# Output projection as seven block products in 512-column blocks, convolution taken apart, weight sums shared with GpSimd, in a hybrid layer

## The chip, the cores and the metric

The kernel runs on one core of one Trainium2 chip. The metric is device time in microseconds (us) for one execution of the whole layer; lower is better. The number quoted for a kernel is the median of its runs.

## The reference

One layer of a streaming encoder for 256 tokens of width 2048, everything in float32. `q, k, v` and the convolution's inputs `b, c, u` come out of one projection of the normalised input. Attention (8 heads) gives 1024 channels, a gated convolution of width 3 gives the other 1024, and `w_o` (2048 x 2048) maps both back onto the residual `h`. Then follow a mixture of 32 experts and a gate.

```python
proj = rms_norm(h, g_mix) @ w_in                      # 2048 -> 6144
q, k, v, gate_b, gate_c, u = split(proj)
attn_out = diff_attention(q, k, v, ...)               # 1024 channels
z = gate_b * (conv3(gate_c * u) + conv_b)             # 1024 channels
conv_out = rms_norm(z in 8 groups of 128, g_conv)
h = h + concat([attn_out, conv_out]) @ w_o
h = h + hierarchical_moe(rms_norm(h, g_ffn), ...)     # top 2 of 32 experts
h = h + sigmoid(rms_norm(h, g_ple) @ w_ple_gate) * (p @ w_ple_proj)
```

## The kernel before

Every engine has one instruction list written out by hand in `hybrid_layer`; there is no scheduler. Order between engines comes from counting semaphores: an instruction adds to one when it ends (`then_inc`), and another engine's list stops at `wait_ge`. Weights arrive from HBM in units of 1 MB (128 partitions x 2048 floats) issued by SyncE (SP in the profile) into a ring in SBUF; the first five slots of that ring serve the dense weights (`DENSE_RING`), the MoE weights later use sixteen slots, two at a time.

The stages on TensorE, in order:

- **X**, lines 1438 to 1459: q, k, v. A block of 1024 output columns is computed with seven block products in place of eight (a Winograd form of Strassen's scheme): the 256 tokens and the two 128-row halves of a step give a 2 x 2 split of the left operand, two halves of the columns a 2 x 2 split of the weights. The left operand's four sums (`x_s`) and the weights' four sums (`t`) are computed beside it: `t` has three operations for each unit, on VectorE.
- **G**, lines 1502 to 1519: the convolution's projections, six blocks of 512 channels, `b0, c0, u0, b1, c1, u1` (`G_BLOCKS`, line 66), each of four weight units with two steps `k2` in each. Again seven products a step, here with the weights as the stationary operand, two matmuls of 128 columns for a product. `g_right` (line 900) makes a unit's weight sums on VectorE in three operations: one of 1024 elements (line 909) and two of 512 (lines 911 and 913), into one of three buffers (`g_t`, ring slots 12, 13 and 5). `g_merge` (line 915) adds a finished block's products together out of PSUM. Between these steps TensorE runs attention, one head and token half for a unit (`side`, `side_early`, lines 1379 to 1391): scores, transposes of the attention weights, and their product with `v`, for units 0 to 17. In the last four units `o_turn` (line 1393) transposes the attention output, and VectorE evacuates it (`oT_evac`, line 976).
- **W**, lines 1532 to 1579: the output projection `attn || conv @ w_o`. Two halves of 1024 columns (`wo0`, `wo1`), 16 contraction steps each, direct: a matmul has 128 rows of activations as stationary operand and 512 columns of weights as moving one, 128 matmuls of that kind in all. In the first half, after steps 0 to 3, a matmul with a matrix of ones (line 1573) sums the squares of a pair of convolution groups. VectorE's `conv` (line 982) and `conv_norm` (line 998, with a reciprocal of 512 elements) run in this time, and steps 4 to 7 wait for them (`s_z`). Each PSUM bank is added to `h` (line 1050). In the second half `transpose_rows` (line 1291) turns blocks of the new `h`, and `router` (line 1521) multiplies them with the router's weights.
- The tail of W, lines 1584 to 1591: the last four transposes and eight router steps, ScalarE's copy of the logits (lines 657 and 658), and their transposition back (line 1590).
- The routing on VectorE (lines 1069 to 1142), beside the product with `w_ple_proj` on TensorE (line 1614), then the first gather (line 1630).
- **MoE**, lines 1639 to 1739: 16 pairs of experts, 24 weight units a pair (line 1676 for `w1` and `w3`, line 1697 for `w2`).
- **Gate**, lines 1771 to 1794, and the output.

In PSUM, each matmul in float32 shows as two records in the profile, so 128 matmuls read as x256.

GpSimd (POOL) has work only up to the second step of G: the constants, then for each of eight steps the scaling of `xT` by the row norm (line 510) and the four sums `x_s` (lines 514 to 519).

SyncE's list (from line 419) loads all dense units in order, unit `i` once unit `i - 5` has been used, and lays the first 16 MB of MoE weights in between: units 10 and 12 after G, unit 8 once the convolution's squares exist, units 0, 2, 4, 6 and 14 at and after the end of W. From then on (`load_turn`, line 405) a slot is loaded again when TensorE has used it.

```python
nc.vector.tensor_tensor(t[:, :, 0:2, :], rows[:, :, :, 256:512], first, ALU.subtract).then_inc(s_bcu_t, 1)
dve.wait_ge(s_bcu_t, 3 * n + 1)
nc.vector.tensor_tensor(t[:, :, 2, :], rows[:, :, 1, 256:512], t[:, :, 0, :], ALU.subtract).then_inc(s_bcu_t, 1)
dve.wait_ge(s_bcu_t, 3 * n + 2)
nc.vector.tensor_tensor(t[:, :, 3, :], t[:, :, 2, :], rows[:, :, 1, 0:256], ALU.subtract).then_inc(s_bcu_t, 1)
```

These five lines are a unit's weight sums; products 5 and 7 need the first, product 6 the second, product 4 the third.

Of the kernel before, what the change touches and what calls it, by code (L numbers as in the profile page):

```python
# [25 lines left out]
P = 128  # L26
# [39 lines left out]
G_BLOCKS = ("b0", "c0", "u0", "b1", "c1", "u1")  # L66
X_UNITS = 24
G_UNITS = 24

# [22 lines left out]
def hybrid_layer(nc, a, out):  # L92
    with ExitStack() as ctx:
# [37 lines left out]
        hsq = sb("hsq", [P, T, 2])  # L131
# [18 lines left out]
        oT = ring[:, 6, :].rearrange("p (k s) -> p k s", k=HEADS)  # L150
# [61 lines left out]
        s_dense = sem("s_dense")  # L212
# [7 lines left out]
        s_bcu = sem("s_bcu")  # L220
        s_bcu_p = sem("s_bcu_p")
        s_bcu_t = sem("s_bcu_t")
        s_bcu_s = sem("s_bcu_s")
        s_bcu_p1 = sem("s_bcu_p1")
        s_bcu_c = sem("s_bcu_c")
# [17 lines left out]
        s_cu = sem("s_cu")  # L243
        s_zsq = sem("s_zsq")
# [5 lines left out]
        s_h = sem("s_h")  # L250
# [21 lines left out]
        def tp_bank(n, b):  # L272

            return (b, b % 3, 5 if b == 1 else 7)[n]
# [8 lines left out]
        base = {"wo0": 0, "wo1": 7 + 4}  # L283
        DENSE_END = 2 * (7 + 4)
# [40 lines left out]
        def g_unit_used(eng, n):  # L325

            if n % 4 < 3:
                eng.wait_ge(s_bcu, 3 * (n // 4) + n % 4 + 1)
            else:
                eng.wait_ge(s_bcu_p, 7 * (n // 4) + 7)  # L330
# [4 lines left out]

        def bank_ended(blk, p):

            return 7 * blk + min(ENDS.index(p) // 2 * 2 + 2, 7)

        def unit_done(name, k):  # L340

            return base[name] + k + 1

        def bank_done(name, b):
            return base[name] + 7 + b + 1

# [3 lines left out]
        dense_units += [(w, k) for w in ("wo0", "wo1") for k in range(8)]  # L350
        dense_at = {u: i for i, u in enumerate(dense_units)}

        def dense_used(eng, i):
# [3 lines left out]
            elif name in G_BLOCKS:  # L357
                g_unit_used(eng, i - X_UNITS)
            else:
                eng.wait_ge(s_dense, unit_done(name, k) if k < 7 else bank_done(name, 3))  # L360
# [7 lines left out]
        def dense_source(name, k):  # L368
# [4 lines left out]
            return a["wo"][int(name[2]), k]  # L373
# [21 lines left out]
        def _(sp):  # L395
# [25 lines left out]
            for i, (name, k) in enumerate(dense_units):  # L421
# [10 lines left out]
                if i == X_UNITS + G_UNITS + DENSE_RING - 1:  # L432
                    sp.wait_ge(s_bcu_p, 7 * len(G_BLOCKS))
                    sp.wait_ge(s_bcu_c, 4 * len(G_BLOCKS))
                    for u in (10, 12):
                        load_moe(0, u, moe_in)
                if i == X_UNITS + G_UNITS + DENSE_RING + 5:
                    sp.wait_ge(s_zsq, 4)
                    load_moe(0, 8, moe_in)
            for u in (0, 2, 4, 6, 14):  # L440
                if u < DENSE_RING:
                    i = max(j for j in range(len(dense_units)) if j % DENSE_RING in (u, u + 1))
                    dense_used(sp, i)
                elif u < RING_OWN:
# [1415 lines left out]
```

## Time and profile before

| what | value |
|---|---|
| time, median of 3 runs | 1504.7 us (1504.03 to 1505.03) |
| the profiled execution, its own time | 1504.69 us |
| its span in the profile | 1503.0 us |
| TensorE busy | 1472.0 us, 98% of the span |
| VectorE busy | 520.3 us, 35% |
| ScalarE busy | 198.0 us, 13% |
| GpSimd busy | 46.4 us, 3% |
| chain that ended last | TensorE 89%, DMA 9%, VectorE 1%, issue 1% |

The span is the time from the first to the last instruction that the profiler saw; the time is what the device took, 1.7 us more. "Busy" is the share in which an engine worked at all, an average over stages. The chain is followed back from the last instruction to what released it each time, so it says which engine or transfer the end hung on. In rows of the trace, PE is TensorE, PEld its weight loads, DVE VectorE, ACT ScalarE, POOL GpSimd, and SPq the DMA issues of SyncE's list.

### The profile page before, as it was taken

To read this page: it belongs to the slowest core of one execution; us is meant where nothing else is said; L and a number is where in the kernel's file an instruction comes from. 1 tells how busy PE (TensorE), PEld (TensorE's weight loads), DVE (VectorE), ACT (ScalarE), POOL (GpSimd) and SP (SyncE) were. 2 spreads that over 40 slices of the span, in tenths; PEclk is the share of its full clock that TensorE was granted. 3 is DMA by queue.
4 is the path that set the end of the run, shared out by engine and by line. 5 is a ranking of instruction groups with operands and counts; after the bars stand their busy time and mean duration, and the time that the engine had idled before them with its cause. 6 is when DMAs were issued, how large, how long until landed. Compare 5 with 4: busy or idle time off the path is not lost.

```text
span 1503.0 us, 21498 instructions
## 1 busy us (share of the span) xinstructions
PE 1472.0 (98%) x8994; PEld 883.8 (59%) x8994; DVE 520.3 (35%) x912; ACT 198.0 (13%) x369; POOL 46.4 (3%) x59
## 2 busy tenths in 40 slices
PE   7999999999999999999999998999999999998998
PEld 3444899984446565665665664655655655654443
DVE  7668777775013022022012012012012111111774
ACT  2110211100013001011011011011011011010310
POOL 0008300000000000000000000000000000000000
PEclk9999999999999999999999999999999999999999
DMA  9565334555527999999999999999999999999630
GB/s 361 175 211 203 149 141 143 215 200 200 220 78 289 428 427 428 428 428 430 428 429 428 429 429 426 428 426 429 428 428 429 427 430 428 427 426 424 263 140 28
DMA packets 44223, 499.15 MB, mean 332 GB/s; under 512 B 4840, under 2 KB 7048, under 8 KB 8840
## 3 DMA queue, kind: packets, MB, share of 16 engines
q1 hardware_dynamic: 41184, 492.85, 79.2%
q10 hardware_dynamic: 2984, 5.52, 1.4%
q8 instruction: 40, 0.66, 0.2%
q14 instruction: 15, 0.12, 0.0%
HBM read 494.68 MB, written 3.67 MB: 332 GB/s over the span
## 4 chain that ended last, share of the span: by engine, by line
PE 89%; DMA 9%; DVE 1%; issue 1%; ACT 0%; SPq 0%; DVEq 0%; ACTq 0%
PE ps L1676 23%; PE ps L1697 15%; PE ps L1498 10%; PE ps L1436 10%; PE ps L1630 8%; PE ps L1550 7%; PE ps L1769 6%; PE ps L1658 6%; DMA xa<-in_moe 4%; DMA ring<-in_moe 4%; PE ps L1359 1%; PE ps L1305 0%; PE ps L1686 0%; DMA ring<-in_w_qkv 0%; PE ps L1375 0%
## 5 line engine op out<-in xcount | busy, mean ns | idle before, releaser
L1676 PE MATMUL ps<-ring,xa 128*64 128x256 f32 x3584 | 394.9, 381 | 5.3 <-DMA ring<-in_moe 4.8
L1676 PEld LDWEIGHTS ps<-ring,xa 128*64 128x64 f32 x3584 | 255.5, 137 | 138.9 <-DMA ring<-in_moe 7.8
L1697 PE MATMUL ps<-ring,work 128*64 128x512 f32 x896 | 196.2, 594 | 1.5 <-DMA ring<-in_moe 1.0
L1205 DVE TENSOR_TENSOR h<-ps,h 128x512 f32<-128x512 f32 x128 | 88.5, 692 | 248.2 <-PE ps L1658 248.2
L1198 DVE TENSOR_TENSOR work<-ps,work 128x256 f32<-128x256 f32 x32 | 13.6, 425 | 428.3 <-PE ps L1676 428.3
L1697 PEld LDWEIGHTS ps<-ring,work 128*64 128x64 f32 x896 | 63.1, 137 | 122.5 <-issue 118.1
L1630 PE MATMUL ps<-work,xn 128*128 128x128 f32 x1024 | 120.9, 276 | 0.0
L1630 PEld LDWEIGHTS ps<-work,xn 128*128 128x128 f32 x1024 | 116.8, 192 | 6.2 <-issue 6.2
L1658 PE MATMUL ps<-bias,work 128*128 128x512 f32 x256 | 114.8, 599 | 0.0
L1550 PE MATMUL ps<-ring 128*128 128x512 f32 x256 | 111.9, 593 | 0.0
L1498 PE MATMUL ps<-ring 128*128 128x128 f32 x768 | 95.2, 275 | 0.0
L1498 PEld LDWEIGHTS ps<-ring 128*128 128x128 f32 x768 | 90.4, 192 | 0.0
L1436 PE MATMUL ps<-ring 128*128 128x512 f32 x192 | 87.8, 598 | 0.0
L1658 PEld LDWEIGHTS ps<-bias,work 128*128 128x128 f32 x256 | 47.1, 190 | 66.7 <-issue 66.7
L1550 PEld LDWEIGHTS ps<-ring 128*128 128x128 f32 x256 | 48.1, 190 | 58.7 <-issue 58.7
L1498 PE MATMUL ps<-xa,ring 128*128 128x128 f32 x576 | 78.5, 275 | 0.0
L1436 PE MATMUL ps<-ring,xa 128*128 128x512 f32 x144 | 69.5, 607 | 7.5 <-DMA ring<-in_w_qkv 7.5
L1166 DVE TENSOR_TENSOR xa<-ps,cols 128x512 f32<-128x512 f32 x64 | 44.3, 692 | 87.0 <-PE ps L1630 87.0
L1498 PEld LDWEIGHTS ps<-xa,ring 128*128 128x128 f32 x576 | 71.4, 192 | 1.1 <-issue 0.5
L694 ACT ACTIVATE bias<-ps 128x512 f32<-128x512 f32 x64 | 38.2, 597 | 246.6 <-PE ps L1697 246.6
L1436 PEld LDWEIGHTS ps<-ring 128*128 128x128 f32 x192 | 37.1, 193 | 47.2 <-issue 44.3
L1676 PE MATMUL ps<-xa 128*64 128x256 f32 x512 | 58.1, 379 | 2.1 <-DMA xa<-in_moe 2.1
(245 smaller groups left out, 1000.8 us busy)
## 6 DMA issues: line engine op xcount, KB each, us to landing
ring<-in_moe SPq DMA_DIRECT2D x168, 2048.0 KB, 25.2
xa<-in_moe SPq DMA_DIRECT2D x24, 2048.0 KB, 28.3
ring<-in_w_qkv SPq DMA_DIRECT2D x24, 1024.0 KB, 7.2
ring<-in_w_bcu SPq DMA_DIRECT2D x24, 1024.0 KB, 4.8
ring<-in_wo SPq DMA_DIRECT2D x16, 1024.0 KB, 4.8
ring<-in_gate SPq DMA_DIRECT2D x16, 1024.0 KB, 18.9
xa<-in_xT SPq DMA_DIRECT2D x4, 512.0 KB, 8.4
h<-in_x SPq DMA_DIRECT2D x2, 1024.0 KB, 10.7
```

The lines of the kernel that those rows point to most:

```text
L694: nc.scalar.activation(y[:, c * 512:(c + 1) * 512], ps[:, 4 + c, :], ACT.Copy).then_inc(s["y"], 1)
L1166: nc.vector.tensor_tensor(xg[:, 4 * m:4 * m + 4, :], ps[:, m % 2, :].rearrange("p (k s) -> p k s", k=4), gain, ALU.mult).then_inc(s["xg"], 1)
L1205: nc.vector.tensor_tensor(hb, ps[:, (c + 2) % 4, :], hb, ALU.add).then_inc(s["add"], 1)
L1359: m = nc.tensor.matmul(ps[:, 6 + b, c * nk:(c + 1) * nk], att_q[:, c, hd, t * P:(t + 1) * P], att_k[:, hd, 0:nk], start=True, stop=True)
L1436: return nc.tensor.matmul(ps[:, x_bank[blk][p], :], left, right, start=(k2 == 0), stop=(k2 == 7))
L1498: m = nc.tensor.matmul(ps[:, g_bank(blk, p), c0:c0 + P], w[:, g * P:(g + 1) * P], x, start=(k2 == 0 and j % 2 == 0 and g == 0), stop=(k2 = ...
L1550: return nc.tensor.matmul(ps[:, 4 * half + 2 * t + n, :], lhs, rows[:, kk, n * 512:(n + 1) * 512], start=(k == 0), stop=(k == KT - 1))
L1630: m = nc.tensor.matmul(ps[:, m4 % 2, kk * P:(kk + 1) * P], xn[:, t, k * P:(k + 1) * P], sel[:, t, :], start=(t == 0), stop=(t == T - 1))
L1658: nc.tensor.matmul(ps[:, (n + 2) % 4, :], selwT[:, t * P:(t + 1) * P], y[:, c * 512:(c + 1) * 512], start=True, stop=True).then_inc(s["sca ...
L1676: m = nc.tensor.matmul(ps[SLOTS * half:SLOTS * (half + 1), 2 + 2 * e + w, 0:SUB], xg[:, k, SLOTS * e:SLOTS * (e + 1)], rows[:, kk, SUB * h ...
L1697: m = nc.tensor.matmul(ps[SLOTS * e:SLOTS * (e + 1), 4 + c, :], hidT[:, e, k % 2, SLOTS * (k // 2):SLOTS * (k // 2 + 1)], rows[e][:, k, :] ...
L1769: return nc.tensor.matmul(ps[:, gate_bank[half][p], :], left, right, start=(k2 == 0), stop=(k2 == 7))
```

## The change

**W in seven products.** `w_o` is laid out in four blocks of 512 columns (`w0` to `w3`), four units each, like the blocks of G, and each block is computed with seven products a step. Activations are the stationary operand, 256 weight columns the moving one: 4 blocks x 8 steps x 7 products = 224 matmuls of 256 columns in place of 128 of 512. The left operand's sums `oz_s` come from GpSimd for steps 0 to 5 (`oz_sums`) and from VectorE for steps 6 and 7 (`z_sums`). `h_merge` adds the products and `h` together in eleven VectorE operations for a block, in place of the two adds of 512 columns. A block's row blocks are transposed and routed during the next block; the last two blocks remain for the tail.

**b's second half last.** G's blocks run as `b0, c0, u0, c1, u1, b1`, so the convolution's input is complete one block earlier.

**Convolution taken apart.** `conv` is now only the three taps; the product with `gate_b` is `conv_gate`; the squares move to ScalarE (`z_square`). `conv` for the first two pairs runs on VectorE in units 12 and 13 of G, for the others in units 20 and 21, the first `conv_norm` in unit 22. The first two sums of squares move on TensorE from W to unit 20 of G.

**Weight sums shared.** From unit 3 of G on (`POOL_FROM`), and for all 16 units of W, the second and third weight sum run on GpSimd; VectorE keeps the first.

**Loads.** Of the MoE units, only unit 10 is loaded early, after G; 0 when its slot's last dense unit is used; 2, 4, 6, 12 when W's products have ended, 8 when the last merge has, and 14 as before.

The core of the diff, by place:

```diff
-G_BLOCKS = ("b0", "c0", "u0", "b1", "c1", "u1")
+G_BLOCKS = ("b0", "c0", "u0", "c1", "u1", "b1")
+W_BLOCKS = ("w0", "w1", "w2", "w3")
+POOL_FROM = 3
...
+        ozT = ring[:, 6:8, :].rearrange("p a n -> p (a n)").rearrange("p (k s) -> p k s", k=KT)
+        oz_s = xa[:, (KT + HEADS) * S:].rearrange("p (j b s) -> p j b s", j=4, b=8)
...
                 if i == X_UNITS + G_UNITS + DENSE_RING - 1:
-                    for u in (10, 12):
-                        load_moe(0, u, moe_in)
-                if i == X_UNITS + G_UNITS + DENSE_RING + 5:
-                    sp.wait_ge(s_zsq, 4)
-                    load_moe(0, 8, moe_in)
-            for u in (0, 2, 4, 6, 14):
+                    load_moe(0, 10, moe_in)
+            for u in (0, 2, 4, 6, 12, 8, 14):
...
GpSimd
+            def oz_sums(b):
+                pool.wait_ge(*((s_oT, b + 1) if b < 4 else (s_z, b - 3)))
+                nc.gpsimd.tensor_tensor(oz_s[:, 0, b, :], a21, a22, ALU.add).then_inc(s_oz_s, 1)
+                nc.gpsimd.tensor_tensor(oz_s[:, 2, b, :], a11, a21, ALU.subtract).then_inc(s_oz_s, 1)
+                nc.gpsimd.tensor_tensor(oz_s[:, 1, b, :], oz_s[:, 0, b, :], a11, ALU.subtract).then_inc(s_oz_s, 1)
+                nc.gpsimd.tensor_tensor(oz_s[:, 3, b, :], a12, oz_s[:, 1, b, :], ALU.subtract).then_inc(s_oz_s, 1)
+            for n in range(POOL_FROM, G_UNITS + W_UNITS):
+                g_sum_ready(pool, n, 1)
+                nc.gpsimd.tensor_tensor(t[:, :, 2, :], rows[:, :, 1, 256:512], t[:, :, 0, :], ALU.subtract).then_inc(s_blk_t2, 1)
+                g_sum_ready(pool, n, 2)
+                nc.gpsimd.tensor_tensor(t[:, :, 3, :], t[:, :, 2, :], rows[:, :, 1, 0:256], ALU.subtract).then_inc(s_blk_t2, 1)
+                for b in {23: (0,), 24: (1,), 25: (2, 4, 3), 26: (5,)}.get(n, ()):
+                    oz_sums(b)
...
ScalarE
+            def z_square(m):
+                act.wait_ge(s_z_b, m + 1)
+                nc.scalar.activation(zsq[:, m % 2, :].rearrange("p (g s) -> p g s", g=2), z[:, 2 * m:2 * m + 2, :], ACT.Square)
+            for w in range(4):
+                g_first(len(G_BLOCKS) + w)
+                if w == 3:
+                    xT_evac(1, R_FFN, 7)
                 for t in range(T):
+                    h_square(w, t)
+                if w < 3:
+                    xT_evac(1, R_FFN, 2 * w + 1)
             row_norm(1)
...
VectorE, g_right and the loop over G's units u
+                nc.vector.tensor_tensor(t[:, :, 0:2, :], rows[:, :, :, 256:512], first, ALU.subtract).then_inc(s_blk_t, 1)
+                if n >= POOL_FROM:
+                    return
...
+                if u == G_UNITS - 1:
+                    conv_gate(2)
+                    conv_gate(3)
+                g_right(u + 3)
                 if u < UNITS:
                     weights(u)
+                if u in (12, 13):
+                    conv(u - 12)
+                    conv_gate(u - 12)
                 if u in (OT_UNIT, OT_UNIT + 1):
-                    conv(u - OT_UNIT)
+                    conv(u - OT_UNIT + 2)
+                if u == OT_UNIT + 2:
+                    conv_norm(0)
...
VectorE, after that loop
+            conv_norm(1)
+            conv_norm(2)
+            z_sums(6)
+            g_right(G_UNITS + 3)
+            conv_norm(3)
+            z_sums(7)
+            g_right(G_UNITS + 4)
+            g_right(G_UNITS + 5)
+            for n in range(3, W_UNITS):
+                if n % 4 == 3:
+                    h_merge(n // 4)
+                if n > 4 and n % 4 == 2:
+                    xT_evac(1, R_FFN, 2 * (n // 4) - 2)
+                if n + 3 < W_UNITS:
+                    g_right(G_UNITS + n + 3)
...
VectorE, h_merge
+                link(nc.vector.tensor_tensor(u[1], product(6), u[0], ALU.add))
+                link(nc.vector.tensor_tensor(uh[0], rows(0, 0), u[0], ALU.add))
+                nc.vector.tensor_tensor(rows(0, 0), product(2), uh[0], ALU.add).then_inc(s_blk_c, 1)
+                link(nc.vector.tensor_tensor(u[2], product(7), u[1], ALU.add))
+                link(nc.vector.tensor_tensor(uh[1], rows(1, 1), u[2], ALU.add))
+                link(nc.vector.tensor_tensor(uh[3], rows(1, 0), u[2], ALU.add))
+                link(nc.vector.tensor_tensor(u[3], product(5), u[1], ALU.add))
+                nc.vector.tensor_tensor(rows(1, 1), product(5), uh[1], ALU.add).then_inc(s_blk_c, 1)
+                link(nc.vector.tensor_tensor(uh[2], rows(0, 1), u[3], ALU.add))
+                nc.vector.tensor_tensor(rows(0, 1), product(3), uh[2], ALU.add).then_inc(s_blk_c, 1)
+                nc.vector.tensor_tensor(rows(1, 0), uh[3], product(4), ALU.subtract).then_inc(s_blk_c, 1)
...
TensorE
+            def w_product(p, w, k2):
+                if w == 0 and p in (1, 2, 4):
+                    pe.wait_ge(*((s_oT, k2 + 1) if k2 < 4 else (s_z, k2 - 3)))
+                elif w == 0 and k2 < 6:
+                    pe.wait_ge(s_oz_s, 4 * OZ_ORDER.index(k2) + 4)
+                elif w == 0:
+                    pe.wait_ge(s_z_s, 4 * (k2 - 6) + 4)
+                if p in (5, 7, 6, 4):
+                    g_sum_ready(pe, 4 * blk + k2 // 2, {5: 1, 7: 1, 6: 2, 4: 3}[p])
+                if k2 == 0 and j % 2 == 0:
+                    g_bank_free(blk, j // 2)
+                left, right = g_operands(p, blk, k2, ozT, oz_s)
+                return nc.tensor.matmul(ps[:, g_bank(blk, p), c0:c0 + 256], left, right, start=(k2 == 0 and j % 2 == 0),
+                                        stop=(k2 == 7), skip_group_check=True)
```

The order in which a step's seven products run is 1, 2, 3, 5, 7, 6, 4 within a block, and 1, 6, 2, 7, 5, 3, 4 (`ENDS`) in a block's first and last step; two products share a PSUM bank. `g_bank_free` waits until the merges of an earlier block have read a bank: in the second block of W, product 5 waits for the first of `h_merge`'s counted additions in the first block, product 4 for the second.

How the change moves instructions on three engines at the passage from G to W:

On TensorE before, W follows G's last transposes (line 1399); a row of x8 is one step of eight matmuls of 512 columns.

```order
L1399 MATMUL ps<-ident,xn 128x128 x4
L1550 MATMUL ps<-ring 128x512 x8
L1573 MATMUL ps<-work,ones 128x512
L1550 MATMUL ps<-ring 128x512 x8
L1573 MATMUL ps<-work,ones 128x512
L1550 MATMUL ps<-ring 128x512 x8
```

On TensorE now, the same place; `ring` alone is a product with the plain activations, `ring,xa` one with their sums.

```order
L1520 MATMUL ps<-ident,xn 128x128 x4
L1670 MATMUL ps<-ring 128x256
L1670 MATMUL ps<-ring,xa 128x256
L1670 MATMUL ps<-ring 128x256
L1670 MATMUL ps<-ring,xa 128x256 x3
L1670 MATMUL ps<-ring 128x256 x3
L1670 MATMUL ps<-ring,xa 128x256 x4
L1670 MATMUL ps<-ring 128x256
L1512 MATMUL ps<-work,ones 128x512
```

Steps of seven matmuls of 256 columns take the place of steps of eight of 512, and only two of the four products with the ones remain in W.

On VectorE now, from the evacuation of the last attention transposes (line 1040) to the first block's merge (line 1134); line 1060 is `conv_gate`, 967 the first weight sum, 1064 and 1066 `conv_norm`, 1111 to 1116 `z_sums`.

```order
L1040 TENSOR_SCALAR ring<-ps,gsub 128x512
L1060 TENSOR_TENSOR ring<-ring 128x512 x2
L967 TENSOR_TENSOR ring<-ring 128x2x512
L1064 RECIPROCAL work<-work 128x512
L1066 SCALAR_TENSOR_TENSOR ring<-ring,cols,work 128x256 x2
L1064 RECIPROCAL work<-work 128x512
L1066 SCALAR_TENSOR_TENSOR ring<-ring,cols,work 128x256 x2
...
L967 TENSOR_TENSOR ring<-ring 128x2x512
L1064 RECIPROCAL work<-work 128x512
L1066 SCALAR_TENSOR_TENSOR ring<-ring,cols,work 128x256 x2
...
L967 TENSOR_TENSOR ring<-ring 128x2x512 x2
L1134 TENSOR_TENSOR ring<-ps,ring 128x256
```

The weight sums of W's units now stand in one list with the convolution's normalisation, and the first merge comes behind all of it.

On GpSimd now, from the weight sums of unit 25 to those of unit 26, where before there was nothing; 545 to 550 are one step's `oz_sums` (steps 2, 4 and 3 stand here one after the other), 555 and 557 the second and third weight sum.

```order
L555 TENSOR_TENSOR ring<-ring 128x2x256
L557 TENSOR_TENSOR ring<-ring 128x2x256
L545 TENSOR_TENSOR xa<-ring 128x128
L546 TENSOR_TENSOR xa<-ring 128x128
L548 TENSOR_TENSOR xa<-xa,ring 128x128
L550 TENSOR_TENSOR xa<-ring,xa 128x128
...
L555 TENSOR_TENSOR ring<-ring 128x2x256
L557 TENSOR_TENSOR ring<-ring 128x2x256
```

Between two units' weight sums stand up to twelve small additions, each step's behind a wait of its own.

## Rows read from the trace of the kernel before

**Rows 1.** Windows: length, busy us by engine (PE, PEld, DVE, ACT, POOL), clock, DMA share, GB/s.

```profile
160.00:330.00 170.00, 170.00 (x1496) 168.78 (x1495) 130.87 (x278) 26.00 (x90) 11.41 (x12) 1.00 0.46 168
330.00:447.40 117.40, 117.40 (x298) 52.26 (x298) 33.71 (x42) 7.87 (x14) 0.00 (x0) 1.00 0.47 179
490.00:1100.00 610.00, 604.44 (x4317) 358.36 (x4314) 102.54 (x166) 70.61 (x117) 0.00 (x0) 0.99 1.01 428
```

**Rows 2.** Chain of waits over the whole span; start us, us, what: two late transfers.

```profile
1156.71 33.15 DMA xa<-in_moe
...
1347.09 30.31 DMA ring<-in_moe
```

**Rows 3.** Chain of waits, 300 to 480 us: end of G, W, its tail, routing, MoE.

```profile
323.40 6.25 PE ps L1498 x56
...
330.09 6.87 PE ps L1550 x16
336.96 0.86 PE ps L1573 x2
...
424.11 0.44 PE ps L1305 x4
...
431.42 0.99 PE ps L1527 x8
...
447.53 2.09 PE ps L1305 x16
...
452.41 0.45 PE ps L1590 x2
...
475.59 4.46 PE ps L1676 x39
```

**Rows 4.** Chain of waits over the whole span, in G: attention scores, 256 columns.

```profile
172.74 0.86 PE ps L1359 x4
```

**Rows 5.** Groups of the page: count | busy us, mean ns | idle before; G on TensorE.

```profile
L1498 PE MATMUL ps<-ring 128*128 128x128 f32 x768 | 95.2, 275 | 0.0
L1498 PEld LDWEIGHTS ps<-ring 128*128 128x128 f32 x768 | 90.4, 192 | 0.0
```

**Rows 6.** SyncE's timeline: start us, us, MoE loads at the end of W and after.

```profile
431.45 17.39 SPq L400 DMA_DIRECT2D ring<-in_moe  x4
...
479.40 21.02 SPq L400 DMA_DIRECT2D ring<-in_moe  x7
```

**Rows 7.** VectorE's groups, 150 to 480 us: count | busy us, mean ns | idle before.

```profile
L909 DVE TENSOR_TENSOR ring<-ring 128x1024 f32<-128x1024 f32 x23 | 28.8, 1251 | 6.7 <-PE ps L1498 6.7
L911 DVE TENSOR_TENSOR ring<-ring 128x512 f32<-128x512 f32 x24 | 17.4, 726 | 0.8
...
L1000 DVE RECIPROCAL work<-work 128x512 f32<-128x512 f32 x4 | 13.4, 3351 | 6.2 <-ACT work L639 6.2
...
L979 DVE TENSOR_SCALAR ring<-ps,gsub 128x512 f32<-128x512 f32 x4 | 3.0, 748 | 3.1 <-PE ps L1399 3.1
...
L1002 DVE SCALAR_TENSOR_TENSOR ring<-ring,cols,work 128x256 f32<-128x256 f32 x8 | 3.5, 482 | 0.1
...
L931 DVE TENSOR_TENSOR ring<-ps,ring 128x256 f32<-128x256 f32 x6 | 2.5, 425 | 1.4 <-PE ps L1498 1.2
```

**Rows 8.** ScalarE's timeline at W's tail: a square of 1024 elements.

```profile
449.80 1.05 ACT L649 ACTIVATE work<-h 128x1024 f32<-128x1024 f32 x1
```

**Rows 9.** Timeline, 116 to 142 us: GpSimd's additions beside VectorE's weight sums.

```profile
118.35 1.48 POOL L514 TENSOR_TENSOR ring<-xa 128x128 f32<-128x128 f32 x1
...
129.49 2.83 POOL L510 TENSOR_TENSOR xa<-xa,x_rstd 128x256 f32<-128x256 f32 x2
...
130.00 1.74 DVE L779 TENSOR_TENSOR ring<-ring 128x1024 f32<-128x1024 f32 x1
...
134.54 0.46 POOL L519 TENSOR_TENSOR ring<-xa,ring 128x128 f32<-128x128 f32 x1
...
140.53 1.41 POOL L510 TENSOR_TENSOR xa<-xa,x_rstd 128x256 f32<-128x256 f32 x2 [0.52 <-PE ps L1436]
```

## Prediction before the run

> **What bounds the kernel now.** I read the windows first, for who is busy in which stage, then the chain of waits, for what the end hangs on, then the groups of the engines that the change loads. In G and in W TensorE is busy without a gap, 170.0 of 170.0 us and 117.4 of 117.4; VectorE has 130.9 us in G but 33.7 in W, and GpSimd 11.4 [rows 1]. G's matmuls show no idle time before them [rows 5]. So up to the MoE the time is TensorE's, and an instruction taken from it there is time saved.
>
> In the MoE the DMA moves 428 GB/s at a share of 1.01 [rows 1], and the chain's last pairs hang on transfers, 33.15 us from 1156.71 and 30.31 us from 1347.09 [rows 2]. That stage ends when its 403 MB have arrived. Its steady transfers begin at 479.40 us, with the first reloaded slot, 3.8 us after its first product at 475.59 [rows 3, 6], and nothing behind that point is edited. So whatever moves the 475.59 moves the end by as much, provided that the first 16 MB are in place by then. The whole question is that one start.
>
> **The sum, against the profiled execution's own 1504.69 us** (which is the median of the runs, 1504.7). A measurement of this kernel can tell about 0.2%, 3 us, from no change.
>
> *W's products.* From 330.09 to the first transposes of the tail at 447.53 TensorE took 117.44 us [rows 3]: 256 records of 512 columns at 6.87 / 16 = 0.429 us, four products with the ones at 0.86, four groups of transposes at 0.44, eight router steps, four in 0.99. Now there are 4 x 8 x 7 = 224 matmuls of 256 columns, 448 records. No sustained run of 256 columns with full stationary operands is in the trace; the nearest are four scores in 0.86 us, 0.215 each [rows 4]. From below, half of 0.429 is also 0.215; from above, twice the 128-column record, 6.25 / 56 = 0.112, is 0.223 [rows 3]. I take 0.215, the row of that size: 96.3 us (96.2 to 100.0). A weight load for each record is no obstacle: G's last 192 ns and stand behind records at a pace of 112 ns [rows 3, 5]. With two products with the ones left (1.72), six groups of transposes (2.64) and twelve router steps (2.97), W is 103.6 us: **13.8 saved**.
>
> *Moved into G.* Two products with the ones, **1.7 back**. Nothing else in G changes for TensorE. Its attention waits on VectorE, which gets `conv` for two pairs in units 12 and 13 but loses 21 x 2 weight sums of 0.72, 30 us [rows 7]; I cost that at nothing. If VectorE were late there, the transposes of the attention weights in those two units would wait, by 2 or 3 us.
>
> *The tail.* Before, 4.9 us from 447.53 to 452.41 [rows 3]. Half the transposes and routers are gone (-2.0), but the list behind the last product is longer: five additions of 0.425 on VectorE [rows 7], then one evacuation and two squares on ScalarE ahead of the logits' copies, where a square of 1024 took 1.05 [rows 8]. I take **0.7 back**, between 0.5 gained and 1.5 lost.
>
> *The new wait.* VectorE's list is the tight one. Let B be the end of G. Row by row [rows 7]: the evacuation of the third group of attention output can start one unit (6.69 us [rows 3]) before B; 0.75, a first weight sum of 1.25 and `conv_norm` (3.35 + 2 x 0.48 = 4.31) end at about B. Then G's last merge (7 x 0.425), 0.75, two gates of 0.73, and 1.25: B + 6.3. Two `conv_norm`: 14.9. Four left sums at about 0.3 each (estimated from 0.425 for 256 elements): 16.1. Weight sum, `conv_norm`, left sums: 22.9. Two weight sums: 25.4. The first eight operations of `h_merge`: **B + 28.8**. TensorE without waits reaches product 4 of w1's first step after two ones and 62 products: 1.72 + 62 x 0.430 = **B + 28.4**. That product needs exactly that addition. The two meet within half a microsecond, with VectorE undisturbed.
>
> It will be disturbed. A weight sum of 1024 elements takes 1.25 us in the mean [rows 7] and took 1.74 beside GpSimd [rows 9], some 40% more. Of the list behind B, about 13 us read two operands from SBUF; stretched throughout, that is 5.2 us, and GpSimd is active about half of the time and not always against such an operation. So the wait lies between 0.4 and 6 us; I take **2.3**, nearer to the lower end because the reciprocals, a third of the list, read one operand. It falls on products 6, 5 and 4 of w1's first step and the last steps of w0; waiting TensorE has only W behind it. In the later blocks a merge (11 x 0.425) and four weight sums make 10 us of 24, so it does not come back.
>
> *GpSimd.* A pair of 256-element additions took 1.41 us undisturbed and 2.83 beside VectorE, a 128-element one 0.46 and 1.48 [rows 9]. By the step from 128 to 256 (0.25 us) a sum of 512 is about 1.2 us undisturbed and, doubled like the pair, 2.8 disturbed. Between B - 5 (sums of unit 25) and product 6 of unit 28 at B + 26.2 it has eight sums and four steps of left sums; a step's four, at 0.46 doubled likewise, take 3.7 us, the four steps 14.7. I take 1.7 us a sum, nearer to the undisturbed end as VectorE's reciprocals and reads of PSUM leave it alone: 8 x 1.7 + 14.7 = 28.3 of 31.2, so it costs nothing. That cover is gone from 2.1 us a sum on.
>
> The trace has GpSimd at twice its time beside VectorE, and VectorE stretched [rows 9]. The Trainium skill speaks against this share of the change: GPSIMD Engine Reference, Engine selection, sends elementwise work on a tile to VectorE, with GpSimd about half as fast for two inputs, and its Specifications have both share the SBUF interface when a VectorE instruction has two SBUF inputs. By its figure (4497 ns for 2048 elements) a sum of 512 would be about 1.1 us, an estimate, which leaves the sum here as it is.
>
> *Loads.* MoE units 12 and 8 (2 MB each) now come after W. Behind W's last product stand five loads and unit 14; 2.1 MB at 428 GB/s is 4.9 us, 29.4 in all. From W's end to the first reload there were 31.9 us (447.53 to 479.40 [rows 3, 6]), now 0.7 more. It fits with 3 us to spare: nothing.
>
> Total: 13.8 - 1.7 - 0.7 - 2.3 = 9.1 us earlier. **1495.6 us.**
>
> **Rivals.**
>
> *No wait at the seam, or a long one.* The ends above give 1492.4 (13.9 - 1.7 + 0.5 - 0.4 saved) and, with the wait at 6 us, 1499.3; with 0.223 us a record as well, 1503.
>
> *GpSimd becomes the bound; slower.* From 2.1 us a sum it holds unit 28 up, from 3.0 us each later unit of W too, since a unit is 14 products, 6.0 us, on TensorE and has two sums. At 3.1 us it is 8 x 3.1 + 14.7 - 31.2 = 8.3 late at unit 28 and 0.2 in each of twelve units, 10.7, against 11.4 saved without waits: there the change turns. At 3.5: 11.5 + 12 = 23.5 late, 1504.7 - 11.4 + 23.5 = **1517 us**. For it: the longest 128-element addition, 1.48, times four is 5.9. Against: scaled from the 256-element pair it is 2.8 at most, and both were taken while VectorE ran weight sums without a pause. This is what the Trainium skill's selection rule (GPSIMD Engine Reference, Engine selection) would lead to.
>
> *The transfers eat it.* If the loads moved behind W ran late, the DMA's steady stretch would begin later than 3.8 us after the first product. Two loads, 9.8 us, less the 3 to spare: 1495.6 + 6.6 = **1502 us**, within 0.2% of no change. For it: the MoE ends on the DMA [rows 2]. Against: the count above.
>
> **Chances.** The forecast with its unknown ends (1492 to 1500): 0.75. GpSimd or VectorE late by more, 1500 to 1503: 0.12, most of it still faster. Transfers: 0.05. GpSimd as the bound: 0.08. That gives faster by over 0.2% 0.86, within 0.2% 0.06, slower 0.08. The range 1492 to 1502 takes the first two cases and leaves out the rest.
>
> **What would show it.** Right: W's first product to the tail's transposes near 106 us with 448 records at 0.215; TensorE's waits of 1 to 4 us at the end of w0 and in w1's first step, put down to VectorE or GpSimd, none in w2 and w3; GpSimd's sums of 512 at 1.2 to 2 us; the MoE's first product near 466.5 and the last pairs on transfers as before. Wrong: records above 0.22; waits of GpSimd in G or in every unit of W; a steady DMA stretch that starts more than 5 us after the first MoE product.

## The result and the profile after

The changed kernel takes **1500.34 us** (1499.51 to 1501.22, 12 runs), the kernel before in the same session 1503.73 us (1503.07 to 1505.03, 12 runs): a ratio of 0.9975, 95% interval 0.9968 to 0.9982. It is faster by 3.4 us. The forecast was 9.1 us faster, so the sign holds and more than half of the gain is missing. 1500.34 lies within the range that was given.

The windows of the changed kernel, in the columns of [rows 1]:

```profile
160.00:330.00 170.00, 165.92 (x1431) 162.21 (x1431) 141.94 (x241) 26.85 (x92) 70.33 (x63) 1.00 0.44 161
330.00:447.40 117.40, 113.87 (x574) 96.67 (x574) 65.09 (x97) 14.70 (x37) 48.13 (x47) 1.00 0.46 166
490.00:1100.00 610.00, 603.81 (x4274) 363.56 (x4270) 103.23 (x167) 72.35 (x118) 0.00 (x0) 0.99 1.01 428
```

The first row is the surprise. TensorE, which had no gap in G, has 4.1 us of them, and VectorE, which was to become freer there, has 11 us more to do (141.9 against 130.9). The MoE's row is as it was. What TensorE waited for, from the weight loads' side (PEld) and the products' (PE), 158 to 340 us; columns: what waited and for what, us in total, times, longest:

```profile
PEld ps L1475 <- DVE work L1025: 3.3, 4, 1.3
PE ps L1475 <- DVE work L1025: 2.4, 4, 1.1
PEld ps L1483 <- DVE work L1016: 2.3, 3, 0.9
PE ps L1483 <- DVE work L1016: 1.7, 3, 0.8
```

Both are attention's: the transposes of its weights (L1475) wait for the weights (L1025), and the products with v (L1483) wait for the copy of those transposes (L1016). By the weight loads' idle time these waits are 3.3 + 2.3 = 5.6 us, which is nearer to what G lost (5.9 us, below) than the products' 4.1. The later waits, in the view of TensorE's waits from 0 to 480 us:

```profile
PE ps L1707 <- ACT work L718: 1.6, 1, 1.6
PE ps L1413 <- DVE h L1143: 1.0, 1, 1.0
PE ps L1670 <- DVE h L1141: 0.8, 1, 0.8
```

L1670 is W's products: the seam between w0 and w1 costs 0.8 us. L1413 and L1707 are the tail's transposes of h and of the logits. The chain of waits, 300 to 480 us, against [rows 3]:

```profile
329.66 6.25 PE ps L1621 x56
336.35 6.05 PE ps L1670 x28
...
447.24 0.45 PE ps L1707 x2
...
470.43 9.64 PE ps L1793 x87
```

W's first product stands at 336.35 (330.09 before), 28 of its records take 6.05 us, 0.216 each, and the MoE's first product, **T0** from here on, at 470.43 (475.59). On the chain over the whole span the last pair still hangs on a transfer, 5.2 us earlier than in [rows 2]; SyncE's first reload stands 3.8 us behind T0, as it did in [rows 6]:

```profile
1341.87 30.31 DMA ring<-in_moe
```

```profile
474.24 21.02 SPq L422 DMA_DIRECT2D ring<-in_moe  x7
```

T0 is 5.2 us earlier in the profiled execution and the runs only 3.4. The stretch ahead of G, which the change doesn't touch, explains it: the first product of G starts at other times in other executions (158.3 to 160.0 us over the eleven profiles taken here). The timelines of before and of the changed kernel:

```profile
159.62 0.61 PE L1498 MATMUL ps<-xa,ring 128*128 128x128 f32 x4
```

```profile
158.26 0.61 PE L1621 MATMUL ps<-xa,ring 128*128 128x128 f32 x4
```

So the measure to use is a stage's own length. From these rows to the timeline's first product of W (329.93 and 336.19), **G took 170.31 us before and takes 177.93 now**, 7.62 more. With W and the tail below, that makes 3.8 us gained, which fits the runs.

Why VectorE has more to do with 42 sums fewer is read from its groups, 100 to 330 us (columns as in [rows 7]):

```profile
L967 DVE TENSOR_TENSOR ring<-ring 128x1024 f32<-128x1024 f32 x25 | 31.4, 1257 | 9.6 <-PE ps L1621 9.6
L1023 DVE TENSOR_TENSOR inv_sum<-inv_sum,lam 128x1 f32<-128x1 f32 x16 | 19.0, 1187 | 0.6
L1024 DVE TENSOR_SCALAR work<-work,inv_sum 128x256 f32<-128x256 f32 x8 | 11.5, 1443 | 0.3
L1024 DVE TENSOR_SCALAR work<-work,inv_sum 128x128 f32<-128x128 f32 x8 | 10.1, 1262 | 0.3
```

and, for the kernel before, the same operations:

```profile
L962 DVE TENSOR_TENSOR inv_sum<-inv_sum,lam 128x1 f32<-128x1 f32 x16 | 2.6, 163 | 0.6
L963 DVE TENSOR_SCALAR work<-work,inv_sum 128x256 f32<-128x256 f32 x8 | 2.8, 353 | 0.3
L963 DVE TENSOR_SCALAR work<-work,inv_sum 128x128 f32<-128x128 f32 x8 | 2.6, 322 | 0.3
```

The large sum that stayed with VectorE (L967) is as long as it was. But a multiplication of **one** element in each partition takes 1187 ns where it took 163, and the scaling behind it 1443 and 1262 where it took 353 and 322. That is 16 x 1.02 + 8 x 1.09 + 8 x 0.94 = 32.6 us, more than the 42 x 0.726 = 30.5 us that the sharing took off. Most of the other 9 us is the convolution, of which four pairs stand in this window where two did: its taps take 11.6 us in place of 3.8, and its first products 3.3 in place of 1.6. The timeline of one unit shows what stands beside them (start us, us, engine):

```profile
250.05 1.22 DVE L967 TENSOR_TENSOR ring<-ring 128x1024 f32<-128x1024 f32 x1
...
251.18 0.16 DVE L1022 RECIPROCAL inv_sum<-exp_sum 128x2 f32<-128x2 f32 x1
...
251.35 1.27 POOL L555 TENSOR_TENSOR ring<-ring 128x512 f32<-128x512 f32 x1 [7.38 <-DVE ring L967]
251.38 1.25 DVE L1023 TENSOR_TENSOR inv_sum<-inv_sum,lam 128x1 f32<-128x1 f32 x1
252.66 1.45 DVE L1024 TENSOR_SCALAR work<-work,inv_sum 128x256 f32<-128x256 f32 x1
252.69 1.27 POOL L557 TENSOR_TENSOR ring<-ring 128x512 f32<-128x512 f32 x1
...
254.15 0.48 DVE L1025 SCALAR_TENSOR_TENSOR work<-work,inv_sum 128x256 f32<-128x256 f32 x1
...
254.68 0.20 PEld L1475 LDWEIGHTS ps<-ident,work 128*128 128x128 f32 x2 [0.83 <-DVE work L1025]
```

The large sum's end releases GpSimd, whose first sum begins just as VectorE reaches the multiplication. The multiplication ends with that sum, the scaling just after the next one. Each stands for a whole GpSimd instruction. The starts lie too close together to show which engine went first: the multiplication's row begins 0.03 us behind its sum's, the scaling's 0.03 us ahead. That both stood is read from their lengths. GpSimd's own sums, which the forecast watched, are short (groups, 150 to 470 us):

```profile
L555 POOL TENSOR_TENSOR ring<-ring 128x512 f32<-128x512 f32 x37 | 48.2, 1302 | 141.5 <-DVE ring L967 141.5
L557 POOL TENSOR_TENSOR ring<-ring 128x512 f32<-128x512 f32 x37 | 48.0, 1297 | 2.9
```

### The profile page after: what moved, and what is told of

Read it like the earlier page. It is cut to its first block, busy times and chain, and to the rows that moved or that the text cites. A ratio compares the mean times of both kernels' runs of the same rounds, so it can differ in the third digit from the quotient of the medians.

```text
span 1497.8 us, 22090 instructions
## 1 busy us (share of the span) xinstructions
PE 1461.8 (98%) x9186; PEld 928.3 (62%) x9186; DVE 561.4 (37%) x926; ACT 202.5 (14%) x385; POOL 154.8 (10%) x157
## 4 chain that ended last, share of the span: by engine, by line
PE 87%; DMA 7%; DVE 4%; issue 1%; ACT 0%; SPq 0%; DVEq 0%; ACTq 0%
PE ps L1793 25%; PE ps L1814 15%; PE ps L1557 10%; PE ps L1747 8%; PE ps L1621 8%; PE ps L1775 7%; PE ps L1670 6%; PE ps L1886 6%; DMA ring<-in_moe 4%; DMA xa<-in_moe 2%; DVE work L1024 1%; DVE inv_sum L1023 1%; PE ps L1467 0%; DVE ring L967 0%; PE ps L1413 0%
## 5 line engine op out<-in xcount | busy, mean ns | idle before, releaser
L1793 PEld LDWEIGHTS ps<-ring,xa 128*64 128x64 f32 x3584 | 262.9, 138 | 132.8 <-DMA ring<-in_moe 6.0
L1621 PEld LDWEIGHTS ps<-ring 128*128 128x128 f32 x768 | 90.4, 192 | 0.0
L1557 PE MATMUL ps<-ring 128*128 128x512 f32 x192 | 86.6, 592 | 0.0
L1557 PEld LDWEIGHTS ps<-ring 128*128 128x128 f32 x192 | 36.6, 190 | 46.2 <-issue 43.1
L967 DVE TENSOR_TENSOR ring<-ring 128x1024 f32<-128x1024 f32 x40 | 50.9, 1276 | 37.2 <-PE ps L1670 27.6
L555 POOL TENSOR_TENSOR ring<-ring 128x512 f32<-128x512 f32 x37 | 48.2, 1302 | 141.5 <-DVE ring L967 141.5
L1670 PE MATMUL ps<-ring,xa 128*128 128x256 f32 x256 | 61.3, 379 | 0.0
```

Source lines behind the costliest of these rows:

```text
L555: nc.gpsimd.tensor_tensor(t[:, :, 2, :], rows[:, :, 1, 256:512], t[:, :, 0, :], ALU.subtract).then_inc(s_blk_t2, 1)
L1557: return nc.tensor.matmul(ps[:, x_bank[blk][p], :], left, right, start=(k2 == 0), stop=(k2 == 7))
L1621: m = nc.tensor.matmul(ps[:, g_bank(blk, p), c0:c0 + P], w[:, g * P:(g + 1) * P], x, start=(k2 == 0 and j % 2 == 0 and g == 0), stop=(k2 = ...
L1670: return nc.tensor.matmul(ps[:, g_bank(blk, p), c0:c0 + 256], left, right, start=(k2 == 0 and j % 2 == 0), stop=(k2 == 7), skip_group_chec ...
L1793: m = nc.tensor.matmul(ps[SLOTS * half:SLOTS * (half + 1), 2 + 2 * e + w, 0:SUB], xg[:, k, SLOTS * e:SLOTS * (e + 1)], rows[:, kk, SUB * h ...
```

## Experiments

**The theory.** Some VectorE operations, when they come together with a GpSimd sum or just behind its start, stand until that sum is over. In G that takes 2 us a unit from VectorE, so it can no longer fit `conv` of two pairs into units 12 and 13 (3.7 us each with its gate), and TensorE waits for attention's weights. **Rivals:** A, `conv` alone is too much there; B, the sharing alone is the cost, wherever `conv` stands; C, G is longer for another reason. Each kernel is the changed one with the edit shown. G's length and T0 are taken from the timelines, as above; 172.02 would be 170.31 and the two products with the ones.

| kernel | median us | ratio to before, 95% interval | G us | T0 us |
|---|---|---|---|---|
| control, unchanged | 1500.23 | 0.9974 (0.9963 to 0.9984) | 177.92 | 470.9 |
| conv late | 1497.29 | 0.9953 (0.9940 to 0.9967) | 174.55 | 468.0 |
| weights first | 1498.80 | 0.9962 (0.9948 to 0.9975) | 176.14 | 469.5 |
| sharing in W only | 1496.61 | 0.9947 (0.9933 to 0.9960) | 173.88 | 467.8 |
| conv late, weights first | 1495.38 | 0.9942 (0.9928 to 0.9955) | 172.79 | 467.9 |
| W only, conv late | 1495.03 | 0.9939 (0.9925 to 0.9952) | 172.02 | 466.2 |
| no sharing | 1501.89 | 0.9988 (0.9979 to 0.9998) | 173.86 | 472.8 |
| W only, conv late, logits | 1494.50 | 0.9937 (0.9924 to 0.9951) | 172.02 | 465.2 |
| GpSimd's sums halved | 1496.79 | 0.9950 (0.9937 to 0.9964) | 174.58 | 466.8 |

**The control.**

> The changed kernel once more, so that the others stand beside it on one chip. Theory (VectorE's list is too full in units 8 to 15 of G, since two small operations of each unit's attention wait for a whole GpSimd sum and two pairs of conv stand there too): TensorE's waits on attention in G add to about 4 us again, lines 1475 and 1483, and the MoE's first product comes near 470.4. Rival (a chance of one execution): the waits are gone, and the median is nearer to the forecast, 1495 to 1497.

Measured: 1500.23 us, G 177.92. In these two executions G's length repeats to 0.01 us.

**conv late.**

```diff
-                if u in (12, 13):
-                    conv(u - 12)
-                    conv_gate(u - 12)
+                if u in (16, 17):
+                    conv(u - 16)
+                    conv_gate(u - 16)
```

> conv and conv_gate of the first two pairs in units 16 and 17, behind the last attention, instead of 12 and 13; nothing else. Theory (both together): the waits in G fall from 4.1 us to about 1, those of units 8 to 11 remain, time 3 us below the changed kernel. Rival A (conv alone was at fault): waits 0, time 4 us below. Rival B (the sharing alone was at fault): waits stay at 3 us or more, time the same within 1 us. W is the same in all three.

Measured: 1497.29 us, G 3.4 us shorter. Attention's last weights are made in unit 15, so from unit 16 on TensorE has no such wait. The two operations are as long as before (1188 and 1448 ns), and some of the wait stays:

```profile
PE ps L1475 <- DVE work L1025: 1.0, 2, 0.7
PE ps L1483 <- DVE work L1016: 0.3, 1, 0.3
```

So the sharing alone already makes VectorE late (2.5 us of G), and `conv` more so: against A alone.

**weights first.** The attention's four operations go ahead of the next unit's large sum, so that GpSimd's sums start behind them.

```diff
-                g_right(u + 3)
                 if u < UNITS:
                     weights(u)
+                g_right(u + 3)
```

> In VectorE's list a unit's attention weights now come ahead of its first weight sum, so that GpSimd's sums start behind the small operations; conv stays in units 12 and 13. Theory: the one-element product falls from 1.19 us to about 0.2 and the scaling from 1.4 to about 0.4, 2 us a unit, and the waits in G from 4.1 to between 0.5 and 2 (conv still stands there); time 2 to 3.5 us below the changed kernel. Rival A (conv alone): the two operations may get short, but the waits stay near 4 us. Rival C (the two operations are long for another reason than GpSimd's sums, as a scalar read): they stay at 1.2 and 1.4.

Measured: 1498.80 us, 1.4 us below the control where the theory gave 2 to 3.5; G 1.8 us shorter. One wait of 2.0 us (of the products with v, for L1016) stays, in the `conv` units. At its end and behind it, from 274 to 280 us, the granted clock was 0.72 in the mean, part of it at 1.2 GHz, where the changed kernel's was 1.00, at 2.4 GHz. By that share the clock makes up 1.7 us of this G (an estimate, 0.28 x 6 us), so the edit itself took off more than the 1.8. The runs scatter from 1496.86 to 1500.82, and how much the edit is worth alone stays open. VectorE's groups and a unit of the timeline of this kernel:

```profile
L1024 DVE TENSOR_SCALAR work<-work,inv_sum 128x256 f32<-128x256 f32 x8 | 2.8, 354 | 0.3
L1023 DVE TENSOR_TENSOR inv_sum<-inv_sum,lam 128x1 f32<-128x1 f32 x16 | 2.7, 169 | 0.5
```

```profile
253.35 1.27 POOL L555 TENSOR_TENSOR ring<-ring 128x512 f32<-128x512 f32 x1 [7.14 <-DVE ring L967]
254.30 0.42 DVE L1008 TENSOR_TENSOR work<-ps,bias 128x256 f32<-128x256 f32 x1 [1.03 <-PE ps L1467]
254.69 1.27 POOL L557 TENSOR_TENSOR ring<-ring 128x512 f32<-128x512 f32 x1
254.76 0.42 DVE L1010 TENSOR_REDUCE neg_max<-work 128x2 f32<-128x256 f32 x1
255.09 0.41 DVE L1016 COPY work<-ps 128x256 f32<-128x256 f32 x1
...
255.43 0.68 DVE L957 SCALAR_TENSOR_TENSOR sq_junk<-xn 128x128 f32<-128x128 f32 x1
```

The same operations with the same operands are short again because GpSimd's sums start later. What now runs beside those sums, an addition with one operand in PSUM, a maximum with one operand, a copy out of PSUM, keeps its time. Only the square (L957, two reads of SBUF) ends just behind the sum, 0.68 us where it takes 0.28 without. So both the kind of operation and the order decide. What is gained on the small operations is paid in part elsewhere: the convolution's taps (L1052, two reads of SBUF) now meet more of the sums and take 947 ns in the mean, 724 in the changed kernel and 484 before, which fits the wait that stays in the `conv` units.

**Sharing in W only.** GpSimd takes sums from unit 24 on, VectorE all of G's.

```diff
-POOL_FROM = 3
+POOL_FROM = 24
...
+            oz_sums(0)
...
             for n in range(POOL_FROM, G_UNITS + W_UNITS):
-                for b in {23: (0,), 24: (1,), 25: (2, 4, 3), 26: (5,)}.get(n, ()):
+                for b in {24: (1,), 25: (2, 4, 3), 26: (5,)}.get(n, ()):
```

> GpSimd takes the second and third weight sum only from unit 24 on, W's units; in G VectorE makes all three again; conv stays in units 12 and 13. Theory: the two small operations are short again (0.16 and 0.35 us), VectorE's own sums cost 1.45 a unit in their place, and the waits in G are 0.5 to 3 us, near unit 13; time between 1 and 3.5 us below the changed kernel. Rival B (the sharing alone): waits 0. Rival A (conv alone): waits of 4 us or more, since VectorE has more to do than in the changed kernel.

Measured: 1496.61 us, 3.6 us below the control, just past the theory's 3.5; G 4.0 us shorter, with `conv` still in units 12 and 13. VectorE is busy for 139.4 us between 160 and 330 us with 42 sums more, against 141.9: in G the sharing relieved nothing. 1.9 us of G stay, `conv`'s own part. That is against B alone.

**conv late and weights first.** Both edits shown above.

> Both edits at once: the convolution of the first two pairs in units 16 and 17, and the attention's weights ahead of the next weight unit's large sum. Theory (the 4.1 us that TensorE waited for VectorE in G is the convolution in units 12 and 13 on a VectorE that the GpSimd sums slow by some 2 us a unit): the convolution alone gave back 2.9 us, and what was left were 1.3 us of waits in G; with the short inv_sum operations those go too, so no wait of TensorE for VectorE of over 0.3 us between 160 and 330 us, MoE's first product near 466.9, time 1496.2 us. Rival (the first edit had already taken all that VectorE costs, the rest is TensorE's own): 1497.3 us, as with the convolution alone.

Measured: 1495.38 us, 0.8 below the theory and 1.9 below the rival; no wait of attention for VectorE is left in G. G is still 0.77 us longer than 172.02: the two scalings of the attention output (L1035), beside a GpSimd sum, take 2.26 us each, 1.22 where GpSimd has no sums in G; the merge behind them (L990) is late, and G's own products wait for the bank that it frees (0.2 us; their weight loads stand idle for 0.34 and 0.28). T0, 467.9, is 1.0 later than forecast: in this one execution the granted clock of 443 to 455 us, the tail and the routing, was 0.86 in the mean, part of it at 1.2 GHz, where the changed kernel's was 1.00, at 2.4 GHz.

**W only, conv late.** The edit of sharing in W only with that of conv late.

> GpSimd shares the weight sums in the output projection alone (from unit 24), and the convolution of the first two pairs stands in units 16 and 17. Theory: with the sums off GpSimd in G and the convolution in units 12 and 13 there were still 1.1 us of waits, which are the convolution's 30 per cent of the loss without the lock; they go, time 1495.6 us, T0 near 466.8. Rival (without GpSimd's sums the place of the convolution costs nothing, and the 1.1 us are of another cause): 1496.6 us.

Measured: 1495.03 us, 0.6 below the theory. G is 172.02 us, and its window (columns as in [rows 1]) has no gap on TensorE:

```profile
160.00:330.00 170.00, 170.00 (x1484) 167.83 (x1482) 141.14 (x286) 28.43 (x94) 22.31 (x24) 1.00 0.47 168
```

172.02 less 170.31 is 1.71, two products with the ones. All that G lost beside those is accounted for by VectorE's two burdens, so C falls. Each alone costs less: the sharing 2.5 us of G (in conv late), `conv` 1.9 (in sharing in W only); both together 5.9. That fits an engine with some room left, where the first delay costs less than the next (argued, not tried by itself).

**No sharing.** POOL_FROM = 40, and GpSimd's left sums stand in a loop of their own.

```diff
-POOL_FROM = 3
+POOL_FROM = 40
...
+            for b in (0, 1, 2, 4, 3, 5):
+                oz_sums(b)
```

> No weight sum on GpSimd at all, VectorE makes all three of each unit in G and in W; the convolution stays in units 12 and 13. Theory: in G this is the kernel that shares in W alone (waits of 1.1 us); in W VectorE has 32 more sums of 0.72 us, 23 us in some 106 us in which it was busy for about a third, so W lengthens by under 1 us (a wait at the seam at most): 1496.6 to 1497.6 us, and sharing is worth nothing to TensorE anywhere. Rival (VectorE's list at the seam between the first and the second block of W is the tight place, and the sharing pays there): TensorE waits 2 to 4 us more at the seam, 1499 to 1501 us.

Measured: 1501.89 us; the theory failed, and the rival (1499 to 1501) is the nearer one. G is that of sharing in W only (173.86 and 173.88), but the runs are 5.3 us longer. The two longest of TensorE's waits between 331 and 372 us, and VectorE's timeline at the seam:

```profile
PE ps L1672 <- DVE ring L1068: 1.5, 1, 1.5
PE ps L1672 <- DVE h L1143: 1.1, 1, 1.1
```

```profile
354.00 3.34 DVE L1066 RECIPROCAL work<-work 128x512 f32<-128x512 f32 x1
357.38 0.88 DVE L1068 SCALAR_TENSOR_TENSOR ring<-ring,cols,work 128x256 f32<-128x256 f32 x2
```

VectorE runs without a gap from 329.89 to 368 us, and L1068's z arrives at 358.3 where TensorE wants it 1.5 us earlier. A stage average (79.9 us of 117.4) hid a list that is full at its start. So the sharing is worth 5 us in W, and costs in G. Of the 5 us some 1.7 (an estimate, 0.21 x 8 us) are a lower clock right behind these waits: from 358 to 366 us it was 0.79 in the mean, part of it at 1.2 GHz, and 1.00 in sharing in W only.

**Logits ahead of the root.** W only, conv late, and on ScalarE:

```diff
-            row_norm(1)
             act.wait_ge(s_logT_zero, 1)
             ...
             nc.scalar.activation(logT[64:100, :], ps[64:100, 6, 0:S], ACT.Copy).then_inc(s_logT, 1)
+            row_norm(1)
```

> As the kernel that shares in W alone with the convolution in units 16 and 17, and ScalarE copies the two halves of the logits ahead of the root of the row sums. Theory: the tail's wait of 1.6 us of the logits' transposes for ScalarE falls by 0.3 to 0.5 us, as the two copies no longer stand behind the root (0.29 us and its wait of 0.23), time 0.4 us under the kernel without this edit, 1495.2 us. Rival (the row scale that the root gives is wanted as early by VectorE): no change, 1495.6 us.

Measured: 1494.50 us. The transposes of the logits wait 1.0 us in place of 1.6, and the tail from the transposes of h is 3.7 us in place of 4.3; between its times and those without this edit (1494.05 to 1494.85 and 1494.03 to 1495.70) the runs can't tell. It has the lowest median, below the kernel before, and its interval of the ratio doesn't touch the changed kernel's.

**GpSimd's sums halved.** If an operation stands for a whole GpSimd instruction, shorter instructions must shorten it.

```diff
-                nc.gpsimd.tensor_tensor(t[:, :, 2, :], rows[:, :, 1, 256:512], t[:, :, 0, :], ALU.subtract).then_inc(s_blk_t2, 1)
+                for r in range(2):
+                    nc.gpsimd.tensor_tensor(t[:, r, 2, :], rows[:, r, 1, 256:512], t[:, r, 0, :], ALU.subtract).then_inc(s_blk_t2, 1)
```

and the second sum likewise, with the count that waits for them doubled.

> Each of GpSimd's sums as two instructions of 256 elements in place of one of 512; nothing else changed (convolution in units 12 and 13, GpSimd's sums from unit 3). From the sums of 512 (1.30 us) and of 128 (0.49 to 0.71) a half takes about 0.8 us. Theory (a VectorE operation of this kind stands for the whole of the GpSimd instruction that came just before it): the multiplication of inv_sum falls from 1187 ns to 650 to 850, the scaled weights of 256 from 1443 to 950 to 1150, those of 128 from 1262 to about 1000; VectorE gets some 0.8 us a unit back, TensorE's wait in G falls from 4.1 us to about 2.5, time near 1498.7 us. Rival (both engines slow each other in proportion as long as GpSimd is active, which it now is for longer): the two operations keep 1.2 and 1.4 us or get longer, other operations of VectorE get longer too, and the wait stays at 4 us or grows, 1500.2 us or more.

Measured: 1496.79 us, G 174.58. GpSimd's and VectorE's groups:

```profile
L556 POOL TENSOR_TENSOR ring<-ring 128x256 f32<-128x256 f32 x74 | 55.0, 764 | 123.5 <-DVE ring L969 123.5
```

```profile
L1025 DVE TENSOR_TENSOR inv_sum<-inv_sum,lam 128x1 f32<-128x1 f32 x16 | 10.9, 679 | 0.6
L1027 DVE SCALAR_TENSOR_TENSOR work<-work,inv_sum 128x256 f32<-128x256 f32 x8 | 7.2, 900 | 0.3
...
L1026 DVE TENSOR_SCALAR work<-work,inv_sum 128x256 f32<-128x256 f32 x8 | 6.3, 784 | 0.3
```

The one-element multiplication falls with the instruction that it stands behind, from 1187 to 679 ns, although GpSimd is now active for longer (81.3 us against 70.3 in G's window): slowing in proportion to GpSimd's activity is out. Two things were not foreseen. The scaling of 256 fell further than the theory's 950 to 1150, to 784, and a third operation (L1027, 485 ns before) now stands behind the third half. The three together are 2.36 us where they were 3.12. The time is 1.9 us below what the theory gave, as G is 3.3 us shorter in place of the 1.6 forecast: 0.76 us a unit given back of some 2 takes more than half of G's loss away, which fits an engine with some room left (argued, as above).

## Why the prediction was wrong: its steps one by one

- **"Nothing else in G changes for TensorE … I cost that at nothing."** This step failed. Measured: 177.93 - 170.31 - 1.71 = **5.9 us**, and the mechanism was in none of the rivals; the case "GpSimd or VectorE late by more" holds the measured time, but its numbers (1499.3, 1503) are those of the seam. The step subtracted 30 us of sums from VectorE's list and took every other row of the list over unchanged. The disturbance was known ([rows 9]), but was priced as a stretch "some 40% more", in proportion to a size, and only at the seam. A wait is not in proportion: a one-element operation paid 1.02 us, the scaling of 256 elements 1.09. The trace of before had no small operation that stood so (163 ns in the mean of all 16), since GpSimd was active for 11.4 of G's 170 us [rows 1]; pricing the two VectorE operations that follow a unit's large sum at a whole sum each, the prediction's own 1.2 us, would have given 1.9 us a unit more than their 0.16 and 0.35. The note that a late VectorE would cost "2 or 3 us" named the place and stayed outside the sum.
- **W's products, 103.6 us, and the seam's wait, 2.3.** Together 105.9, measured 336.35 to 442.01, 105.7. The split was off: the wait was 0.8, and the records (0.216 for 0.215) with the rest of W took 1.2 more. That the two errors cancel is luck. The place of the wait was right: the product reached at B + 28.4 by the count waited until 29.3.
- **Moved into G, 1.7.** 1.72 in one row of the chain, `314.56 1.72 PE ps L1512 x4`, which holds the four halves of the two products.
- **The tail, 0.7 back.** 442.01 to 447.24 is 5.23 us against 4.88: 0.35 back, half of what was forecast.
- **GpSimd, 1.7 us a sum, costs nothing.** 1.30 us. No wait of TensorE for it stands in the changed kernel's trace, so the rival in which it becomes the bound has no support. No sharing at all shows what it is worth in W.
- **Loads, nothing.** The reload stands 3.8 us behind T0 as before, and the last transfer moved as T0 did. The rival on transfers falls.

The sum corrected by these rows: 11.77 (W and its wait) - 1.71 - 5.91 - 0.35 = 3.8 us, and the runs have 3.4. That the time lies in the range all the same is luck: the range's room was worked out for a long wait at the seam and for longer records, and G's loss fell into it. The count with G whole is borne out as well: conv late and W only is 9.3 us below its before (1495.03 against 1504.29), where the steps other than the failed one gave 9.1.

The rows themselves show the order deciding: 1187 ns where a GpSimd sum starts with the operation, 169 where the sum starts after it. The Trainium skill states this as a rule: "SBUF — State Buffer", section "SBUF: two separate sides", has VectorE and GpSimd share one pair of ports, which is locked for a whole instruction by the one that starts first when the VectorE operation has two operands in SBUF or runs in a two-port mode, and the other stands still. The trace agrees, for the one-element product with two operands, for the scaling (no run shows which mode it ran in), and in that the maximum, the copy out of PSUM and the addition with PSUM kept 0.41 to 0.42 us.

## What to carry to other kernels

Work moved to GpSimd is not free for VectorE: price each VectorE operation of the kinds that stood here (two operands in SBUF, and the scaling) that can start while a GpSimd instruction runs at what is left of that instruction, however small the operation is, and put short ones that others wait for ahead of the operation that releases GpSimd. Share only where the list is full (here the first 30 us of W, which the stage's average doesn't show). Measure a change by a stage's own length when the stretch ahead of it scatters.

## What was not expected of the hardware

- A VectorE product of 128x1 took 1187 ns beside a GpSimd sum of 1302, 163 without; beside sums of 764 it took 679.
- A VectorE operation that stands behind GpSimd is recorded as busy, not as waiting: the window of 160 to 330 us has VectorE at 141.9 us in the changed kernel and at 116.9 in the one with weights first, with 241 and 243 operations. Busy time on VectorE was thus no measure of work here; the mean of a small operation was.
- TensorE's cost of the waits in G was nearer to its weight loads' idle time than to the products': 5.6 us from the former rows, 4.1 from the latter, and 5.9 by the lengths.
- A wait of TensorE can cost more than its own length: behind one of 2.0 us (weights first) and behind those of 1.5 and 0.4 us at the seam (no sharing) part of the 6 and 8 us around and behind their ends ran at 1.2 GHz.
